# One stage instead of two: output projection and sample work hung between the units of the input projection, two heads of one class side by side

## The edit

The second stage is gone. Its weights come as eight more slabs of the first stage (`os`: the SSD half of `w_out`, `oa`: the attention half), with two units each. The mixed input of the output projection, the gate, x and a fourth weight slot lie in columns of `K_raw`, `K_hi` and `K_lo` that the split x no longer needs after the last k/v unit (`END`). The norm of the SSD half is applied to the products of `os` when they leave PSUM. The sample token's state step and key scores are steps at slots from `SAMPLE` on (42 slots ahead of `END`), its softmax and value mixing are steps after `END`; its dt is the last column of the first stage's dt. Raw and low weights share one ring of 3 slots (4 near the end), and a slab is loaded when the last unit of the slot's earlier user is done. A pair's four turns are now (class 0: head 0, head 1), (class 1: head 0, head 1); before they were (head 0: class 0, class 1), (head 1: ...). g is no longer stored, and attention's output is loaded again but for the last pair, which is gated from its own buffer.

```diff
 ORDER = (...
-         ("g", 0), ("g", 1), ("g", 2), ("g", 3))
+         ("g", 0), ("g", 1), ("g", 2), ("g", 3), ("os", 0), ("os", 1), ("os", 2), ("os", 3), ("oa", 0), ("oa", 1), ("oa", 2), ("oa", 3))
+W_RING = 3
+WIDE_FROM = ORDER.index(("g", 3))
+S_AT, O_COL, Y_AT, G_AT = (i * (OWN + 2) for i in range(4))
+X_AT, W_AT = 2 * (OWN + 2), 3 * (OWN + 2)
...
-    LAST_SLOT = NU + 16
+    LAST_SLOT = NU + 1
...
+    END, SAMPLE = pair_last[KT - 1], pair_last[KT // 2 - 1] + 2
+    assert END == SAMPLE + 42
+    STEPS = 2 * NP
+    scored_at = [SAMPLE + 17 + 3 * n for n in range(STEPS)]
+    NEAR_AT, TURN_S, SUMS_AT, SPREAD_AT, TURN_BACK, MIX_AT = END - 7, END - 5, END + 7, END + 8, END + 10, END + 13
...
             def load_w(s):
-                if s >= 2:
-                    sp.wait_ge(w_split, s)
-                sp.dma_start(w_raw[:, :, :], io["w_slabs"][s - 1]).then_inc(w_in_, 16)
+                if w_after[s] is not None:
+                    sp.wait_ge(mm_done, last_of[w_after[s]] + 1)
+                sp.dma_start(raw_w(s), io["w_slabs"][s - 1]).then_inc(w_in_[w_slot[s]], 16)
...
             def load_table(h):
                 if h >= 2:
-                    sp.wait_ge(s_read, 4 * 2 * (h - 1))
+                    sp.wait_ge(s_read, 4 * (4 * (h // 2) - 1 + h % 2))
...
-                for n in (4 * i + 2 * j for i in range(KT) for j in range(2)):
-                    if u == turn_slot[n] - 4:
-                        load_q(n // 2)
-                        load_table(n // 2)
+                for h in range(H):
+                    if u == turn_slot[first_turn(h)] - 3:
+                        load_q(h)
+                        load_table(h)
...
+                if u == END + 9:
+                    sp.wait_ge(o_stored, 16 * (KT - 1))
+                    sp.wait_ge(late_in, 32)
+                    sp.dma_start(o_all[:, 0:KT - 1, 0:OWN], scr["o"].rearrange("(m p) c q -> p m (c q)", p=P)[:, 0:KT - 1, :]).then_inc(late_in, 16)
+                    sp.wait_ge(late_in, 48)
...
+                    for i in range(NP):
+                        sp.dma_start(values[i], cached(io["cache_v"], i, 0, [[P, KT], [1, P]])).then_inc(late_in, 16)
...
+            def load_own():
+                act.wait_ge(mm_done, END + 1)
...
+                for half in range(2):
+                    some = slice(half * KT // 2, (half + 1) * KT // 2)
+                    act.dma_start(s_raw[:, some, :], by_tile(scr["zT"])[:, some, :]).then_inc(zy_in, 16)
+                    act.dma_start(ys[:, some, 0:OWN], by_tile(scr["ysT"])[:, some, :]).then_inc(zy_in, 16)
+                act.dma_start(x_out, by_tile(io["x_own"])).then_inc(own_in, 16)
...
                 for h in range(H):
-                    if u == turn_slot[2 * h] - 3:
+                    if u == turn_slot[first_turn(h)] - 1:
                         mask_table(h)
...
+                        if unit["kind"] == "os" and unit["m"] == 0:
+                            pe.wait_ge(low, KT * NL + k + 1)
+                        if unit["kind"] == "oa" and unit["m"] == 0 and k in (0, KT - 1):
+                            pe.wait_ge(a_low, 2 if k == 0 else 3)
...
             def part_scores(n, bank, pieces):
-                i, h, cls = n // 4, n // 2 % 2, n % 2
+                i, cls, h = n // 4, n // 2 % 2, n % 2
...
+            def mix_sample():
+                pe.wait_ge(late_in, 16 * (3 + NP))
+                pe.wait_ge(samp_in[2], 16 * 6)
+                turn_bank_free(*last_use)
+                for m in range(KT):
+                    out = k_turn[:, P + 2 * m:P + 2 * m + 2]
+                    for i in range(NP):
+                        pe.matmul(out, values[i][:, m, :], probS[:, i * H + 2 * m:i * H + 2 * m + 2], start=i == 0, stop=False)
+                    last = pe.matmul(out, v_row[:, m * P:(m + 1) * P], probS[0:1, NP * H + 2 * m:NP * H + 2 * m + 2], start=False, stop=True)
+                last.then_inc(sample_made, 1)
...
+            def gate_s(half):
+                some = slice(half * KT // 2, (half + 1) * KT // 2)
+                dve.wait_ge(zy_in, 16 * 4)
+                dve.tensor_tensor(s_raw[:, some, :], ys[:, some, :], s_raw[:, some, :], ALU.mult).then_inc(u_ready, 1)
...
+            def take_out(u):
+                i, m = out_no[u], units[u]["m"]
+                dve.wait_ge(mm_done, u + 1)
...
+                if units[u]["kind"] == "os":
+                    dve.wait_ge(added, i)
+                    dve.tensor_tensor(out_tmp, bank_at[u][:, 0:N_O], rstd_s, ALU.mult).then_inc(out_taken, 1)
+                    dve.wait_ge(out_taken, i + 1)
+                    dve.tensor_tensor(x_out[:, m, :], out_tmp, x_out[:, m, :], ALU.add).then_inc(added, 1)
+                else:
+                    dve.wait_ge(added, m + 1)
+                    dve.tensor_tensor(x_out[:, m, :], bank_at[u][:, 0:N_O], x_out[:, m, :], ALU.add).then_inc(added, 1)
...
-def tail(nc, io, scr, out_stored):
...
         run(project)
-        run(tail)
```

More of the change, by code:

```diff
@@ L194, in project @@
     q_no, stage_no, kv_no, x_no, dt_no = numbered("q"), numbered("z", "g"), numbered("kv"), numbered("x"), numbered("dt")
+    z_no, out_no = numbered("z"), numbered("os", "oa")
+    w_slot, w_after, w_uses = [], [], []
+    for s in range(NS):
+        last_user = {slot: max((t for t in range(s) if w_slot[t] == slot), default=None) for slot in range(W_RING + (1 if s >= WIDE_FROM else 0))}
+        slot = min(last_user, key=lambda r: -1 if last_user[r] is None else last_user[r])
+        w_after.append(s - 1 - sum(1 for t in range(s) if units[first_of[t]]["kind"] == "g") if slot == W_RING and last_user[slot] is None else last_user[slot])
+        w_slot.append(slot)
+        w_uses.append(sum(1 for t in range(1, s + 1) if w_slot[t] == slot))
     x_last, x_first = {}, {}
@@ L251, in project @@
         sb("F_space", [P, 2 * KT * N_F])
+        with ExitStack() as late:
+            samp = late.enter_context(nc.sbuf_tensor("p_samp", [P, 3, 512], F32))
         with ExitStack() as late:
@@ L376, in project @@
         o_stored = sem("o_stored")
-        v_stored, own_stored = [out_stored[f"v{i}"] for i in range(KT)], out_stored["own"]
+        v_stored, own_stored = [out_stored[f"v{b}"] for b in range(2)], out_stored["own"]
         tail_stored = out_stored["tails"]
@@ L405, in project @@
         probT = (probT_even, probT_odd)
+        ring = lambda slot, views, wide: views[:, slot, :, :] if slot < W_RING else wide[:, :, W_AT:W_AT + SLAB]
+        raw_w = lambda s: ring(w_slot[s], w_raw, K_free)
+        lo_w = lambda s: ring(w_slot[s], w_lo, K_hi)
+        part = lambda ap, at: ap[:, :, at:at + N_O]
+        s_raw, s_lo, s_hi = part(K_raw, S_AT), part(K_lo, S_AT), part(K_hi, S_AT)
+        o_all, a_hi = part(K_raw, O_COL), part(K_hi, O_COL)
+        ys, gate, a_lo_ = part(K_raw, Y_AT), part(K_raw, G_AT), part(K_lo, G_AT)
+        x_out = part(K_free, X_AT)
+        steps3 = lambda ap: ap[:, 0:2 * P].rearrange("p (i t) -> p i t", i=2)
+        flat_samp = samp[:, :, :].rearrange("p a n -> p (a n)")
+        samp_A, samp_B, samp_C = (samp[:, i, :] for i in range(3))
+        four = lambda ap: ap.rearrange("p (m n) -> p m n", n=NST)
+        biased, near = flat_samp[0:H, 0:NP * P + 1], flat_samp[0:BUCKETS, 512:512 + NP * P + 1]
+        prob = flat_samp[0:H, 0:NP * P]
+        v_row = flat_samp[0:1, 512:512 + D]
+        values = (ys[:, :, 0:P], ys[:, :, P:2 * P], kdup[:, :, :, :, :].rearrange("p a b c n -> p (a b c) n"))
+        qk = ksq[0:H, 0, :].rearrange("h (i e) -> h i e", i=2)
+        qk_prod = ksq[0:H, 1, 0:HD]
+        n_widened = kraw[:, :, :, :].rearrange("p a b n -> p (a b) n")
+        rstd_s, out_tmp = stage[:, 0, :], stage[:, 1, :]
+        of_class = lambda ap, m, tiles, cls: with_axes(ap[:, m, G_AT:G_AT + 1], [[KV, tiles], [2, P]], cls)
         weight_col = {"q": qk_col[:, 0:1], "k": qk_col[:, 1:2]}
+        first_turn = lambda h: 4 * (h // 2) + h % 2
         def bank_free(engine, u):
@@ L419, in bank_free @@
                 engine.wait_ge(s_scaled, stage_no[u] + 1)
+            elif units[u]["kind"] == "os":
+                engine.wait_ge(out_taken, out_no[u] + 1)
+            elif units[u]["kind"] == "oa":
+                engine.wait_ge(added, out_no[u] + 1)
             else:
@@ L543, in _ @@
             for u in range(first_of[1], LAST_SLOT):
-                if u - 1 in split_after and split_after[u - 1] >= 3 and split_after[u - 1] + 1 < NS:
-                    load_w(split_after[u - 1] + 1)
+                for s in load_at.get(u, ()):
+                    load_w(s)
                 if u % 2 == 0 and u > last_of[1] and part < 4 * H // 2:
@@ L584, in _ @@
                     store_own(pair_end[u - 4])
+                if u == SAMPLE:
+                    load_state(0)
+                if u == SAMPLE + 6:
+                    store_sample_state(0)
+                if u == SAMPLE + 8:
+                    load_state(1)
+                if u == SAMPLE + 14:
```

(104 more changed lines are left out.)

801 lines of the change are left out of this document (334 added, 467 removed).

## The computation

```python
def layer(x, ...):
    h = rmsnorm(x)
    q, k, v, g, z, xbc, dt = split(h @ w_in)
    q, k = rmsnorm_per_head(q), rmsnorm_per_head(k)
    a = silu(g) * dilated_attention(q, k, v)      # 16 heads, dilations 1, 4, 16, merged softmax
    s = rmsnorm(ssd(conv_silu(xbc), dt) * silu(z))
    return x + concat([a, s]) @ w_out
# the sample token: the same, with cached keys and values (3 dilations x 128 rows),
# a recurrent step of the SSD state, and the same w_out
```

## Baseline

| | us |
|---|---|
| median of the timed runs | 1040.69 |
| the profiled execution | 1031.77 |
| its span, slowest core (core 2) | 1029.9 |
| TensorE busy in it | 897.2 (87%) |
| VectorE busy | 570.1 (55%) |
| ScalarE busy | 383.6 (37%) |
| GpSimd busy | 179.6 (17%) |
| bytes moved by DMA | 92.50 MB, mean 90 GB/s |

### Its profile

How to read it: one execution, slowest core, us unless ns; L and a number is a source line. 1 busy time by engine, 2 the same in 40 slices (tenths; PEclk the granted TensorE clock), 3 DMA queues, 4 the chain that set the end, 5 groups by cost and what they waited for, 6 DMA issues and landing times. The chain is left out here.

```text
span 1029.9 us, 18105 instructions; the slowest of 8 cores (1022.4 to 1029.9 us)
## 1 busy us (share of the span) xinstructions
PE 897.2 (87%) x7063; PEld 851.6 (83%) x7063; DVE 570.1 (55%) x1202; ACT 383.6 (37%) x657; POOL 179.6 (17%) x194
## 2 busy tenths in 40 slices
PE   3798789899999799799898999899999998734887
PEld 0568789899999799699898989899999998623867
DVE  3795665666654566654454455455455645515773
ACT  4742433323331322523443343434343446412420
POOL 0172000000000000122424223233232332000100
PEclk9998999999999899899999999999999999865799
DMA  7901232422132131321403232213130404219831
GB/s 157 269 5 58 51 82 54 132 59 69 51 105 56 39 83 49 116 70 62 150 11 128 59 128 63 83 47 93 38 123 7 103 29 144 68 49 262 275 114 51
DMA packets 65604, 92.50 MB, mean 90 GB/s; under 512 B 10863, under 2 KB 58911, under 8 KB 62176
## 3 DMA queue, kind: packets, MB, share of 16 engines
q1 hardware_dynamic: 60552, 90.65, 30.6%
q10 hardware_dynamic: 4968, 0.70, 0.5%
HBM read 80.42 MB, written 19.85 MB: 97 GB/s over the span
## 5 line engine op out<-in xcount | busy, mean ns | idle before, releaser
L980 PE MATMUL bank<-p_w_hi,p_K_hi 128*128 128x256 f32 (+1 forms) x704 | 203.5, 289 | 0.0
L980 PE MATMUL bank<-p_K_hi,p_w_hi 128*128 128x258 f32 (+5 forms) x592 | 187.1, 316 | 13.6 <-DVE p_K_lo L1232 9.2
L980 PE MATMUL bank<-p_w_hi,p_K_lo 128*128 128x256 f32 (+1 forms) x704 | 198.7, 282 | 0.0
L980 PE MATMUL bank<-p_w_lo,p_K_hi 128*128 128x256 f32 (+1 forms) x704 | 198.2, 281 | 0.0
L980 PE MATMUL bank<-p_K_hi,p_w_lo 128*128 128x258 f32 (+5 forms) x592 | 182.8, 309 | 0.0
L980 PE MATMUL bank<-p_K_lo,p_w_hi 128*128 128x258 f32 (+5 forms) x592 | 182.8, 309 | 0.0
L980 PEld LDWEIGHTS bank<-p_w_lo,p_K_hi 128*128 128x128 f32 (+1 forms) x704 | 130.6, 186 | 0.0
L980 PEld LDWEIGHTS bank<-p_w_hi,p_K_hi 128*128 128x128 f32 (+1 forms) x704 | 130.5, 185 | 0.0
L980 PEld LDWEIGHTS bank<-p_w_hi,p_K_lo 128*128 128x128 f32 (+1 forms) x704 | 130.4, 185 | 0.0
L980 PEld LDWEIGHTS bank<-p_K_hi,p_w_hi 128*128 128x128 f32 (+1 forms) x592 | 112.2, 189 | 18.9 <-issue 16.8
L980 PEld LDWEIGHTS bank<-p_K_lo,p_w_hi 128*128 128x128 f32 (+1 forms) x592 | 112.1, 189 | 2.6 <-issue 1.6
(11 more groups left out here) (298 smaller groups left out, 1813.7 us busy)
## 6 DMA issues: line engine op xcount, KB each, us to landing
p_w_raw<-w_slabs SPq DMA_DIRECT2D x26, 1024.0 KB, 6.0
p_table<-bias SPq DMA_DIRECT2D x16, 545.5 KB, 5.5
e_w_lo_raw<-w_outT SPq DMA_DIRECT2D x8, 1024.0 KB, 8.4
p_K_lo_raw<-xT SPq DMA_DIRECT2D x3, 1536.0 KB, 21.6
bias<-rows SPq DMA_DIRECT2D x8, 384.0 KB
p_F_lo_raw<-xT SPq DMA_DIRECT2D x2, 1408.0 KB, 20.1
bias<-rows SPq DMA_DIRECT2D x8, 321.0 KB
p_table<-bias SPq DMA_DIRECT2D x16, 160.0 KB, 6.0
```

The source lines that it names most:

```text
L980: last = pe.matmul(out, left, right, start=k == 0 and i == 0, stop=k == KT - 1 and i == 2)
```

## Expected

TensorE was taken to bound nearly the whole first stage but starve at the end. From 855 us, 69, 19, 6 and 5 give 954; 8 for stalls and 6 ahead give span 968; 10.8 more gives 979 us, range 962 to 1003.

## Measured

The kernel now needs 6.8% less time.

| | before | after |
|---|---|---|
| median of the timed runs, us | 1042.18 | 970.99 (967.11 to 972.26, 4 runs) |
| ratio, fast runs | | 0.9316 (0.9279 to 0.9354) |
| span by core, us | 1022.4 to 1029.9 | 945.4 to 965.3 |
| bytes moved by DMA | 92.50 MB | 90.76 MB |

A forecast was written before the change was run, and what follows sets the result against it.

The forecast's parts named there:

- TensorE is starved at the end of the kernel before, and output units straight behind the input units end that: End of the kernel: 175 us from 855 us on, about 70 starved; 16 output units follow eight g units at once.
- about 70 us starved: Starved time claimed within the 175 us from 855 us to the end of the kernel before.
- the three stretches named: End of the kernel before, TensorE busy: last turns 12.6 of 21 us, stage change 6.0 of 21, output stage 17.4 of 34.
- That last unit lies near 855 us: Eighth k/v pair's last unit, placed from 289 TensorE records in 861 to 911 us: four turns of 36, six units of 24.
- the same sum: From 855 us: units 69, turns 19, norm and sample 6, last store 5, making 954; stalls 8, earlier work 6; span 968.
- Norm, transposes and sample mixing, 6 us: Behind 855 us: norm, sample transposes and sample mixing together take 6 us, called an estimate.
- 8 us for stalls of VectorE and DMA: Behind 855 us: about 14 MB in some 90 us, old tail at most 269 GB/s, so 8 us added.
- Ahead of that unit the change costs 6 us: Ahead of 855 us: sample scores and state on VectorE mostly hide, but tables reload late; 6 us added.
- The priced cost: Ahead of 855 us: 6 us for the sample's VectorE work and tables reloadable only after their pair's third turn.
- The timed median stands 10.8 us above the span: Whole kernel: timed median stands 10.8 us over the profiled span, taking the 968 us span to 979 us.

## Looking back

### Why the prediction was right, and where its steps were not

The forecast was 979 us (962 to 1003), measured 970.99. The direction and its reason were right; that the figure came out so close is luck in part, for two misses cancelled.

The main cause: two parts of the change each save time. With the new stage but weight slabs loaded only once the slab ahead is split, the median span of the cores was 983.8 us, against 1027.2 before: the merged stage, with all else of the change, is worth 43.4. With the ring of slabs alone in the old kernel (three buffers, each loaded when its slab's last use ends) it was 998.8: the ring is worth 28.4, and 28.0 when it is put on top of the merged stage (983.8 to 955.8). These are spans of one execution each. The timed ratios are 0.9562 and 0.9657, and 0.9316 for both: by them the ring saves 3.4% of the old kernel's time alone and 2.5% on top, so the two overlap somewhat.

1. *TensorE is starved at the end of the kernel before, and output units straight behind the input units end that.* Right. From the eighth pair's last unit to the end the kernel took 184.6 us before and 128.1 after; the stage change and the output stage's first loads are where it went: before, TensorE was busy 6.0 of 21 us and then 17.4 of 34, with a single wait of 15.0 us. From the eighth pair's end on it was idle 55.0 us before and 18.1 after, at a granted clock of 0.82 and 0.89 (the slowest core of each). The "about 70 us starved" were read too high: the three stretches named are 76 us long and hold 40 of idle.
2. *That last unit lies near 855 us.* Wrong: it left its bank at 844.5 us on the core that was read, and at 843.0 as the median. The step fitted 289 TensorE records between 861 and 911 us to four turns of attention and six units. Only 120 of them are of units, which makes five, and the other 169 are more than its four turns of 36. The mark could have been read directly: the last unit of a pair has 66 rows. Taken from the true mark, the same sum allows 968 - 6 - 844.5 = 117.5 us behind it, and 128.1 were measured (131.0 on the slowest core).
3. *Norm, transposes and sample mixing, 6 us.* Too small, and without a source. The mixing alone ran from 910.5 to 922.2 us on the slowest core, and with most of it left out the end was 14.9 us shorter (113.2 in place of 128.1). The clock fell from 1.00 to 0.50 within it: four of its products took 1.07 us before the fall and 1.88 behind it.
4. *8 us for stalls of VectorE and DMA.* Right in kind, a little small on the slow cores: TensorE waited 11.6 us on core 3 (10.4 and 1.2), 4.7 on core 2. DMA was full (share 1.03 at 352 GB/s from 855 to 866 us) and VectorE's queue stood for 9.7 us where it gates the SSD output, for loads. Gating one slot later removed that wait on every core; 5.1 us at the attention output and 2.9 at the squares came in its place, 8.7 to 8.8 us of waits on each core where the median had been 7.9, and the time didn't move beyond its interval.
5. *Ahead of that unit the change costs 6 us, for sample steps and for tables that come late with two heads side by side.* Wrong in sign, and the largest miss: this part became 17.5 us faster. The step that failed is one that the sum didn't have: it named the ring of slabs only as a part of the end. In the kernel before, ScalarE's queue waited 19.5 us for slabs from 90 to 475 us, and SyncE's queue waited for splits ahead of the transfers that SSD needs; TensorE waited for the convolution and SSD behind them. With the ring alone the first pair of heads ended at 454.9 us in place of 473.7 and the eighth at 817.9 in place of 843.0. The priced cost exists in part: from the first pair to the eighth the kernel after took 371.3 us and the old kernel with the ring 363.0. That is 8.3 us: 3.0 up to the fourth pair's end, ahead of the sample's steps, and 5.3 behind it, where those steps are. The order of heads alone left the time at 0.9969 (0.9938 to 1.0000). A late table is seen, but once: VectorE waited 5.1 us for one near 470 us, TensorE for none. That the sample's steps are the cause of the 5.3 is argued by their place alone.
6. *The timed median stands 10.8 us above the span.* It stood 5.7 above (970.99 and 965.3), which makes the forecast 5.1 too high. Of the 10.8, 8.9 were the profiled execution being quicker than the median one (1031.77 and 1040.69), which need not repeat; after the change that was 3.9.

The two misses that cancelled, on the slowest core, whose span was forecast: its eighth pair ended at 834.3 us, 16.2 earlier than 844.5 + 6, and behind that it took 131.0 us, 13.5 more than 117.5. That leaves the 2.7 us between 968 and 965.3; the 5.1 of step 6 make up the rest of the 8 us. By the medians of the cores the two are 25.0 and 10.6.

### What to carry to other kernels

Read not only whether TensorE waits for weights, but whether the engines that prepare them do: in an in-order queue a wait of 8.6 us for a slab is paid by whatever stands behind it, and the profile then blames that. A load's own wait does the same to the transfers behind it in the queue that issues it: a 1 KB store behind late slabs took 19.1 us in place of 2.9. Splitting raw data in place makes a ring of three slabs from the space of one raw and two low ones, and lets a load start when a slab's last use ends instead of when the next slab is split. When a stage is dissolved into the one ahead, fix the seam with a mark both traces share before adding up what comes behind it, and price small products by their number and their measured time, not by their work.

### What was not expected of the hardware

The granted clock fell while TensorE was never idle by the profile. In the sample's mixing (32 fp32 products of two columns, two records each, of about 0.25 us at full clock and up to 0.37 us at the lower) it was busy 6.20 of 6.20 us on core 3 at a clock of 0.50, the lower of the two levels (1.2 GHz); before that the clock had been 1.00 and TensorE had issued 258-column matmuls without a gap. The unit behind the mixing took about 4.3 us in place of 2.89. Its matmuls, core 3: 0.42 us each until the clock rose, then 0.28:

```profile
924.66 0.42 PE L1201 MATMUL bank<-p_K_hi,p_w_lo 128*128 128x258 f32 x1
924.88 0.33 PE L1201 MATMUL bank<-p_K_hi,p_w_hi 128*128 128x258 f32 x1
925.05 0.28 PE L1201 MATMUL bank<-p_K_lo,p_w_hi 128*128 128x258 f32 x1
```

The fall is seen on all eight cores. With most of the mixing left out the clock stayed at 1.00 there on all of them. The Trainium skill ("TensorE: Matmul & The Clock Gate", Part 1: The HAM clock gate) says that the gate follows how busy the engine has been recently. The fall in the mixing agrees with it only if busy isn't what the profile counts as busy: the busy share stood at 6.20 of 6.20 us at the lower clock.

The Trainium skill ("TensorE: Matmul & The Clock Gate", Architectural detail: the array is 16× 32×32, not 1× 128×128) also says that ScalarE and VectorE take their queues strictly first in, first out. This case's trace agrees: 9.7 us of VectorE at the gate came back as 10.4 us of TensorE at a scale that has nothing to do with it, and with the gate one slot later the first was gone and the second 0.8 us or less.

A small store was late here with a large transfer issued just ahead of it. The store of the SSD sums, core 0, with slabs loaded late and in the kernel after (KB, us from issue to landing):

```profile
ends<-p_ends SPq DMA_DIRECT2D x1, 1.0 KB, 19.1
ends<-p_ends SPq DMA_DIRECT2D x1, 1.0 KB, 2.9
```

In the first it was issued 1.8 us behind 384 KB of table rows, in the second 15.1 us behind them. The kernel before has it 1.8 us behind them too, and took 16.3 us. That the rows held it up is argued by that order; no run moved them alone.
